# Two-layer hybrid backbone with routed experts: six modulations of layer 1 in layer 0's dispatch stretch, small first loads on GpSimd's queue

### What is the reference?

```python
mod = jnp.dot(jax.nn.silu(c), w_mod) + b_mod            # w_mod: 1024 x 6144 for each layer
mod_c = jnp.dot(jax.nn.silu(c_ctx), w_mod) + b_mod
sh1, sc1, g1, sh2, sc2, g2 = jnp.split(mod[:, None, :], 6, axis=-1)
h = modulate(rms_norm(x, norm1_g), sh1, sc1)            # x * (1 + scale) + shift; hc likewise
p = split_columns(jnp.dot(h, w_in))
# four mixers: retention, grouped attention, HGRN2, differential attention
x = x + g1 * jnp.dot(jnp.concatenate([o_ret, o_gqa, o_hg, o_df], axis=-1), w_out)
h2 = modulate(rms_norm(x, norm2_g), sh2, sc2).reshape(b * t, d)
y = routed_moe(h2, router_w, router_bias, moe_w_gate, moe_w_up, moe_w_down)
x = x + g2 * y.reshape(b, t, d)
```

### Which lines change?

Layer 0's 20 later modulations are split: 14 stay in slots between the mixers' steps, the last six (of layer 1) move behind the output projection: two ahead of the second norm's spread, one behind the transposes of h2, two behind the positions, one behind the index. SyncE loads the weights of the last four behind those of the second expert, and the first expert's weights come after them. The slots of the projections, the turns of the rotation and the output projection in layer 0 are renumbered. At the start, the sixteen small loads are issued by GpSimd once x has landed, SyncE no longer waits for them before it refills the ring, and the first modulation runs between the fourth and the fifth sum of squares.

```diff
+MOD_SIDE, MOD_LAST = MOD_LATER[:14], MOD_LATER[14:]
...
-        mods = [4, 5, 10, 11, 17, 18, 23] + [GQA_SLOT + x for x in (0, 4, 6, 8, 10, 12, 14, 16)] + [df + x for x in (0, 1, 3, 5, 6)]
+        mods = [4, 8, 21, 22, 23] + [GQA_SLOT + x for x in (2, 5, 10, 12, 14, 16)] + [df + x for x in (0, 2, 4)]
...
-        slots[df + (9 if L == 0 else 1) + f].append(("outp", f))
+        slots[df + (8 if L == 0 else 1) + f].append(("outp", f))
...
+LAST_MODS = {
+    "out": [("mod", 0), ("mod", 1)], "ss2b": [("modT", 0), ("modT", 1)], "h2t": [("mod", 2)],
+    "pos": [("mod", 3), ("modT", 2), ("mod", 4), ("modT", 3)],
+    "idx": [("modT", 4), ("mod", 5), ("modT", 5)]}
...
@@ sync
-            for dst, src in small:
-                sp.dma_start(dst, src).then_inc(sem("small_in"), 16)
-            sp.wait_ge(sem("first_in"), 16 * len(first))
-            sp.sem_inc(sem("first_ready"), 1)
-            sp.wait_ge(sem("small_in"), 16 * len(small))
-            sp.sem_inc(sem("small_ready"), 1)
...
-                load_dense(sp, L, RING if L == 0 else 0, 2 * len(DENSE[L]))
+                n_late = 2 * (len(MOD_LAST) - 2) if L == 0 else 0
+                load_dense(sp, L, RING if L == 0 else 0, 2 * len(DENSE[L]) - n_late)
...
-                load_expert(0, 0, None)
+                if L:
+                    load_expert(0, 0, None)
                 sp.wait_ge(sem("mix_read"), L + 1)
                 load_expert(1, 1, None)
+                if L == 0:
+                    load_dense(sp, L, 2 * len(DENSE[L]) - n_late, 2 * len(DENSE[L]))
+                    load_expert(0, 0, None)
...
@@ tensor
-                    pe.wait_ge(sem("first_ready"), 1)
+                    pe.wait_ge(sem("first_in"), 16 * FIRST_LOADS)
...
+                    ps = begin(0, "ss1")
+                    for k in range(KD):
+                        ins = square_sum(ps, "ss1", k, 0)
+                        if k == 3:
+                            pe.wait_ge(sem("cc_silu"), 1)
+                            modulation(0, 0)
+                    end(ins, (0, "ss1"))
...
+                late_modulation("out")
                 spread((L, "ss2b"), (L, "ss2"), 1, lo)
+                late_modulation("ss2b")
...
@@ gpsimd
+            pool.wait_ge(sem("x_in"), 16)
+            for dst, src in small:
+                pool.dma_start(dst, src).then_inc(sem("small_in"), 16)
             pool.wait_ge(sem("mean_sq"), 1)
```

More of the change, by code:

```diff
@@ L51 @@
 MOD_FIRST = 4
+FIRST_LOADS, SMALL_LOADS = 4, 16
 MOD_LATER = [(0, u) for u in range(MOD_FIRST, 12)] + [(1, u) for u in range(12)]
+MOD_SIDE, MOD_LAST = MOD_LATER[:14], MOD_LATER[14:]
 LEVELS = [0, 1, 2, 4, 8, 16, 32, 64]
@@ L137, in side_items @@
     if L == 0:
-        hg = [0, 1, 2, 3, 6, 7, 8, 9, 12, 13, 14, 15, 16]
-        late = [19, 20, 21, 22] + [GQA_SLOT + x for x in (1, 3, 5, 7)]
-        mods = [4, 5, 10, 11, 17, 18, 23] + [GQA_SLOT + x for x in (0, 4, 6, 8, 10, 12, 14, 16)] + [df + x for x in (0, 1, 3, 5, 6)]
-        gss = 8
+        hg = [0, 1, 2, 3, 5, 6, 7, 9, 10, 11, 13, 14, 15]
+        late = [17, 18, 19, 20] + [GQA_SLOT + x for x in (0, 3, 6, 8)]
+        mods = [4, 8, 21, 22, 23] + [GQA_SLOT + x for x in (2, 5, 10, 12, 14, 16)] + [df + x for x in (0, 2, 4)]
+        gss = 7
     else:
@@ L153, in side_items @@
     for n, f in enumerate(ROPED[3:7]):
-        slots[(14 if L == 0 else 15) + n].append(("rope", f))
+        slots[15 + n].append(("rope", f))
     for f in ROPED[7:]:
@@ L159, in side_items @@
         slots[GQA_SLOT + 3 + x].append(("osb", x))
-    for slot, lu in zip(mods, MOD_LATER):
+    for slot, lu in zip(mods, MOD_SIDE):
         slots[slot].append(("mod", *lu))
@@ L177, in dense_order @@
             order.append(item)
-    return order + [("out", L, i) for i in range(2)]
+    order += [("out", L, i) for i in range(2)]
+    return order + ([("mod", *lu) for lu in MOD_LAST] if L == 0 else [])
 DENSE = [dense_order(L) for L in range(LAYERS)]
@@ L227, in softmax_jobs, with last_mods, last_mod_jobs @@
     return jobs
+LAST_MODS = {
+    "out": [("mod", 0), ("mod", 1)], "ss2b": [("modT", 0), ("modT", 1)], "h2t": [("mod", 2)],
+    "pos": [("mod", 3), ("modT", 2), ("mod", 4), ("modT", 3)],
+    "idx": [("modT", 4), ("mod", 5), ("modT", 5)]}
+def last_mods(L, stage):
+    return [(what, *MOD_LAST[n]) for what, n in LAST_MODS[stage]] if L == 0 else []
+def last_mod_jobs(L, stage):
+    return [(lm, what, u) for what, lm, u in last_mods(L, stage)]
 def plan_jobs():
@@ L234, in plan_jobs @@
         segs, tts = segments(L), token_tiles(L)
-        jobs.append((L, "ss1"))
+        if L:
+            jobs.append((L, "ss1"))
         if L == 0:
-            for u in range(MOD_FIRST):
-                jobs += [(0, "mod", u)] + ([(0, "modT", u - 1)] if u else [(0, "ss1b")])
-            jobs.append((0, "modT", MOD_FIRST - 1))
+            jobs += [(0, "ss1"), (0, "mod", 0), (0, "mod", 1), (0, "modT", 0), (0, "ss1b"), (0, "mod", 2), (0, "modT", 1),
+                     (0, "mod", 3), (0, "modT", 2), (0, "modT", 3)]
         else:
@@ L255, in plan_jobs @@
         jobs += [(L, "out", 0), (L, "out", 1), (L, "ss2")] + [(L, "out", f) for f in range(2, KD)]
-        jobs.append((L, "ss2b"))
+        jobs += last_mod_jobs(L, "out") + [(L, "ss2b")] + last_mod_jobs(L, "ss2b")
         jobs += [(L, "router"), (L, "routerT")]
@@ L259, in plan_jobs @@
             jobs += [(L, "h2t", i, half) for half in range(2)]
-        jobs += [(L, "pos"), (L, "idx")]
+        jobs += last_mod_jobs(L, "h2t") + [(L, "pos")] + last_mod_jobs(L, "pos") + [(L, "idx")] + last_mod_jobs(L, "idx")
         for g in segs:
@@ L522, in _ @@
                      (norm1[:, :, :], A["norm1"])]
[L523 to L533, removed]
             for dst, src, name in early:
@@ L675, in _, with late_modulation @@
                 if L == 0:
-                    pe.wait_ge(sem("first_ready"), 1)
-                mean_squares("ss1", 0)
+                    pe.wait_ge(sem("first_in"), 16 * FIRST_LOADS)
+                def late_modulation(stage):
+                    for what, lm, u in last_mods(L, stage):
+                        if what == "mod":
+                            modulation(lm, u)
+                        else:
+                            mod_turn(lm, u)
                 if L:
+                    mean_squares("ss1", 0)
                     spread((L, "ss1b"), (L, "ss1"), 1, 0)
[L680 to L689, removed]
+                else:
+                    ps = begin(0, "ss1")
[5 more added lines that the diff above has]
+                    end(ins, (0, "ss1"))
+                    modulation(0, 1)
+                    mod_turn(0, 0)
+                    spread((0, "ss1b"), (0, "ss1"), 1, 0)
+                    modulation(0, 2)
+                    mod_turn(0, 1)
+                    modulation(0, 3)
+                    mod_turn(0, 2)
+                    mod_turn(0, 3)
+                    pe.wait_ge(sem("small_in"), 16 * SMALL_LOADS)
                 pe.wait_ge(sem("h_ready"), L * PER_LAYER["h_ready"] + KD)
@@ L894, in _ @@
                         end(ins, (L, "h2t", i, half))
+                late_modulation("h2t")
                 ps = begin(L, "pos")
@@ L904, in _ @@
                 end(ins, (L, "pos"))
+                late_modulation("pos")
                 ps = begin(L, "idx")
@@ L912, in _ @@
                 pe.sem_inc(sem("turned", L), 2)
+                late_modulation("idx")
                 for b in range(8):
-                    done = sum(1 for x in range(job_number[(L, "idx")] + 1) if x % 8 == b)
+                    done = sum(1 for x in range(job_number[(L, "yt", segs[0], 0)]) if x % 8 == b)
                     pe.wait_ge(free[b], done)
@@ L1045, in _ @@
                 if L == 0:
-                    act.wait_ge(sem("small_ready"), 1)
+                    act.wait_ge(sem("small_in"), 16 * SMALL_LOADS)
                     flat = lambda ap: ap.rearrange("p a b c -> p (a b c)")
@@ L1167, in _, with last_rows @@
                     head_square(x)
+                def last_rows(a, b):
+                    if L == 0:
+                        for lm, u in MOD_LAST[a:b]:
+                            mod_copy(lm, u)
                 squares(L, "ss2", lo, sem("x_mixed"), L * PER_LAYER["x_mixed"])
                 act.wait_ge(sem("mix_read"), L + 1)
+                last_rows(0, 2)
                 modulate(L, 1, segs, sem("h2_ready"))
@@ L1182, in _ @@
                     act.dma_start(dram[L]["h2"][i * P:(i + 1) * P, :], h2tok[i % 2]).then_inc(sem("h2_stored", i % 2), 16)
+                last_rows(2, len(MOD_LAST))
                 act.wait_ge(sem("one_hots"), L * PER_LAYER["one_hots"] + 1)
@@ L1237, in _ @@
             did, settle = st.did, st.settle
+            small = [
+                (rope[:, :, :], A["k_rope"]), (head_g[:, :, :], A["head_g"]), (dist[:, :, :, :], A["k_dist"]),
+                (decay_logit[:, :, :, :], A["decay"].partition_broadcast(P)),
```

(24 more changed lines are left out.)

### What does the profiler show before the change?

One profiled execution on the slowest core, in us unless ns is written; L12 is line 12 of the kernel. 1 busy time (PEld: TensorE's weight loads), 2 busy tenths in 40 slices (PEclk: granted clock), 3 DMA queues, 4 the chain that ended last, 5 costly groups with the idle time before them and its releaser, 6 DMA issues. The chain is left out here.

```text
span 2075.0 us, 28613 instructions
## 1 busy us (share of the span) xinstructions
PE 1645.9 (79%) x9586; PEld 892.1 (43%) x9586; DVE 536.2 (26%) x1317; ACT 406.8 (20%) x698; POOL 196.3 (9%) x249
## 2 busy tenths in 40 slices
PE   4899998899958887777775688988859877787784
PEld 3345554444524433333332544554545433333332
DVE  2253642254351100000000323543541100100012
ACT  1332242142221110100101321142321111010011
POOL 0033300000000000000001013201000000000001
PEclk9999998888969999999998698998969999999997
DMA  6922333382249999999995321121149999999993
GB/s 256 327 118 122 122 122 122 123 323 82 77 175 397 404 414 409 406 408 405 407 411 237 161 81 41 41 81 41 60 168 387 412 414 417 418 408 409 416 419 136
DMA packets 87677, 538.40 MB, mean 259 GB/s; under 512 B 13352, under 2 KB 14632, under 8 KB 27584
## 3 DMA queue, kind: packets, MB, share of 16 engines
q1 hardware_dynamic: 71616, 496.65, 59.2%
q0 software_dynamic: 9008, 28.35, 4.1%
q10 hardware_dynamic: 6992, 12.62, 1.6%
HBM read 511.33 MB, written 26.25 MB: 259 GB/s over the span
## 5 line engine op out<-in xcount | busy, mean ns | idle before, releaser
L613 PE MATMUL bank<-ring,featT 128*64 128x256 f32 (+1 forms) x2560 | 370.0, 435 | 98.5 <-DMA ring<-in_w_expert 70.5
L613 PEld LDWEIGHTS bank<-ring,featT 128*64 128x64 f32 x2560 | 176.6, 140 | 281.0 <-DMA ring<-in_w_expert 127.1
L613 PE MATMUL bank<-featT 128*64 128x512 f32 (+5 forms) x1248 | 251.7, 504 | 45.1 <-DVE featT L1902 23.4
L613 PE MATMUL bank<-hT,ring 128*128 128x512 f32 (+1 forms) x672 | 267.9, 557 | 18.6 <-ACT hT L1023 18.6
L1897 DVE TENSOR_TENSOR featT<-featT,bank 128x256 f32<-128x256 f32 x64 | 27.0, 421 | 860.2 <-PE bank L613 847.0
L613 PEld LDWEIGHTS bank<-hT,ring 128*128 128x128 f32 x672 | 132.2, 200 | 142.8 <-issue 127.1
L613 PEld LDWEIGHTS bank<-featT 128*64 128x64 f32 (+2 forms) x1248 | 99.9, 149 | 164.1 <-issue 76.1
L613 PE MATMUL bank<-ring,hT 128*128 128x512 f32 (+1 forms) x256 | 103.6, 559 | 0.0
L613 PE MATMUL bank<-scratch,featT 128*64 128x256 f32 x512 | 65.6, 401 | 40.0 <-DMA scratch<-in_w_expert 39.0
L613 PE MATMUL bank<-featT,ring 128*128 128x512 f32 (+1 forms) x256 | 91.2, 503 | 4.0 <-ACTq L1113 2.2
L613 PE MATMUL bank<-mats,sq 128*128 128x1 f32 (+1 forms) x376 | 59.6, 285 | 40.6 <-SPq L542 27.7
(11 more groups left out here) (226 smaller groups left out, 1684.3 us busy)
## 6 DMA issues: line engine op xcount, KB each, us to landing
ring<-in_w_expert SPq DMA_DIRECT2D x192, 1024.0 KB, 28.2
featT<-in_w_expert SPq DMA_DIRECT2D x96, 1024.0 KB, 28.6
ring<-in_w_mod SPq DMA_DIRECT2D x48, 1024.0 KB, 8.1
vtok<-in_w_expert SPq DMA_DIRECT2D x32, 1024.0 KB, 27.0
Wst<-in_w_expert SPq DMA_DIRECT2D x32, 1024.0 KB, 27.9
scratch<-in_w_expert SPq DMA_DIRECT2D x32, 1024.0 KB, 28.4
ring<-in_w_in SPq DMA_DIRECT2D x28, 1024.0 KB, 6.8
y_rows<-zeros POOLq DMA_DIRECT2D x1, 12288.0 KB, 48.7
```

Source lines behind the costliest of these rows:

```text
L613: return pe.matmul(out, lhsT, rhs, start=start, stop=stop, skip_group_check=True, **kw)
```

### How fast was the old version?

| | before |
|---|---|
| median of 3 runs | 2076.61 us (2074.26 to 2081.24) |
| profiled execution: its own time | 2076.79 us |
| profiled execution: span | 2075.0 us |
| PE busy | 1645.9 us (79%) |
| DVE, ACT, POOL busy | 536.2, 406.8, 196.3 us |
| DMA | 538.40 MB, mean 259 GB/s |
| first expert block of layer 0 begins | 617.0 us |

### What happened to the run time?

The edit saved 0.58% of the run time.

| | before | after |
|---|---|---|
| median (lowest to highest), 12 runs each | 2075.19 us (2071.53 to 2081.24) | 2064.24 us (2054.77 to 2072.87) |
| ratio, 95% interval | | 0.9942 (0.9924 to 0.9960), faster |
| profiled execution, span | 2075.0 us | 2062.8 us |
| PE busy; DMA mean | 1645.9 us; 259 GB/s | 1667.6 us; 261 GB/s |

The account below looks back on a forecast made before the run. It took TensorE's waits at the start, its nearly full attention stage and DMA's 410 GB/s in dispatch as limits, with the expert stream's bytes unchanged. Sum: 2076.6 - 13 - 14 + 4 = 2053.6 us, range 2042 to 2067.

Parts of the forecast that it names:

- its three terms: Start 13 us gained, layer 0's attention 14 us gained, dispatch 4 us lost.
- The start, 13 us: Start: sums of squares begin at about 11 us, not 27.70, with a modulation inside them; 13 us gained of 16 possible.
- The fear that GpSimd's issues would hold back its inverse root: Start: GpSimd's sixteen small-load issues may hold back its own inverse root a little; no separate size given.
- Layer 0's mixers, 14 us: Layer 0's attention: six modulations leaving give 11 us of 15, the mostly vanishing 5.0 us weight wait 3 us more.
- The dispatch stretch, a cost of 4 us: Output projection to first expert block: idle takes in four modulations; two at second norm cost 1.5 us, shared DMA 2.5 us.
- The strongest way to a slower kernel: Late weights hold back positions, index and first block; first expert's weights 15 us late; GpSimd's issues eat start gain: 2084 us.

Follow-up runs that it names:

- all eight profiles: One profile each of start alone, moves alone, turns behind the index and rows copied early; two each of the kernels before and after.
- A second pair: No edit: the kernels of before and after executed once more for their stages; 2073.93 and 2064.17 us.

### Why was the prediction right or wrong?

The prediction had the direction and its range held the time, but the gain is half of what it forecast: 12 us (8 to 16) instead of 23. One of its three terms came out as forecast, the second about half as large, and the cost that was taken off twice as large.

**The start, 13 us: right.** It said that TensorE, freed of SyncE's issues of sixteen small loads, would begin its sums of squares at about 11 us instead of 27.70 and keep 13 of the 16 us. It began at 10.78 us and the first projection matmul came 13.3 us earlier. With this half of the change alone the kernel took 2065.98 us against 2077.47 (ratio 0.9948, 0.9929 to 0.9967). **This is the main cause of the measured gain:** the other half alone, the six modulations moved, gave 0.9993 (0.9974 to 1.0012). The half at the start holds three edits (small loads on GpSimd, SyncE free of its wait for them, the first modulation between the sums of squares) that no run takes apart; the trace shows what the first two did, as the wait for SyncE to 27.70 us is gone. The 3.6 us that were not kept are the modulation inside the sums: it took 3.64 us there, and what it saved behind them was used up, as the next two took 3.64 and 2.82 us where before they took 1.92 each, and the turn and the spread behind them 1.5 us more. The fear that GpSimd's issues would hold back its inverse root did not come true; GpSimd waited 10.61 us for the mean. "DMA: Bandwidth & Descriptors" of the Trainium skill says, under "Issuing engines are not separate DMA queues", that issuing from several engines saves only the sequencer's time for it, which it calls usually small relative to the DMA. The trace agrees on what is saved, as the same sixteen loads kept SyncE's issue until 27.58 us before, while the DMA rate of the first 28 us was 362 GB/s before and 355 after; but that time was not small here, 20.3 us for sixteen issues.

**Layer 0's mixers, 14 us: mis-sized, 7 us.** It counted 15 us of TensorE's work for six modulations, took off 4 us for bubbles that they had only filled, and added 3 us for a 5.0 us wait for weights. That wait is indeed gone from TensorE's waits. In the first pair of profiles the stage became 13.9 us shorter, which looks like a hit and is in part luck: over all eight profiles the stage takes 482.4, 472.5 and 480.4 us with the old order (mean 478.5) and 468.5, 472.2, 472.4, 468.5 and 473.6 us with the new one (mean 471.0), so 7 us, with spreads of 10 and 5 us. Where the rest went, in means of the same profiles:

| TensorE in this stage | old order | new order | difference |
|---|---|---|---|
| busy with modulations and their turns (20, then 14) | 67.6 | 48.9 | -18.7 |
| busy with the other 1550 matmuls (1550 or 1551 on record) | 377.9 | 386.3 | +8.4 |
| idle | 33.0 | 35.8 | +2.8 |

The work that left was more than 15 us: a turn had been taken for 0.5 us, and the row that was read for it shows 1.05 us for one turn of eight matmuls. But the same 1550 matmuls then took longer, 376.3 to 379.5 us in the three profiles with the old order and 382.8 to 388.8 us in the five with the new one, and of the 5.0 us of weight wait that went, nothing is left in the idle time. The matmuls that wait for the softmax show both: with the old order 192 of them took 423 to 436 ns each behind 7.3 to 8.6 us of waits, in the two profiles of after 456 and 502 ns behind 12.7 us. So TensorE's slack in the softmax chain swallowed more than the 4 us that were taken off. That the granted clock is what makes these matmuls longer is likely, but not shown for the stage as a whole, where its mean was 0.92 to 0.94 with the old order and 0.91 to 0.93 with the new one.

"TensorE: Matmul & The Clock Gate" of the Trainium skill says in Part 1 that the slower clock is the default state and that activity releases it. The trace agrees so far: before the change, the granted clock was 0.50 (1.2 GHz) over the 3.65 us ahead of the first gathered rows, in which TensorE did nothing, and 1.00 (2.4 GHz) while it ran twelve matmuls of the output projection in 5.42 us. Sixteen matmuls of a modulation took 1.92 us with TensorE busy ahead of them and 3.64 us behind a wait of 4.08 us. What no run here explains is why the same twelve matmuls took 7.45 us, at a mean of 0.72, in the first profile after the change, behind the same 1.00 us wait.

**The dispatch stretch, a cost of 4 us: the step that failed.** It said that TensorE's idle 9.08 us before the index product and 7.47 us before the first gathered rows would take in four modulations at no cost, with 1.5 us for two more at the second norm and 2.5 us for sharing DMA. It cost 8 us (68.5, 69.9 and 68.6 us with the six modulations in their old slots; 78.2, 76.3 and 77.1 us with them moved), which is all that the mixers gained. By parts, in means of three profiles each, from the start of the last part of the output projection:

| part | without the moves | with them | difference | forecast |
|---|---|---|---|---|
| up to the positions product | 46.5 | 45.8 | -0.7 | +1.5 |
| from there to the index product | 11.2 | 17.0 | +5.8 | 0 |
| from there to the first expert block | 11.4 | 14.4 | +3.0 | +2.5 |

- *Up to the positions product: nothing lost.* In two of the three profiles with the moves it comes at 44.6 us, earlier than in any without them (46.1 to 47.3). The two modulations there fill a gap of 2.34 us with 3.64 us, and the spread and the router's products behind them run faster (7.83 instead of 9.62 us for the router's). In the first profile of after it came at 48.3 us, as the twelve matmuls and the two modulations ran slower in that execution (7.45 and 5.34 us).
- *From there to the index product: 5.8 us more, the main loss of the stretch.* It is 11.0 to 11.4 us in the three profiles without the moves and 16.9 to 17.2 us in the three with them. The idle time before the index was long enough for the modulations' own work, but not for what they wait for. TensorE waited 5.3 to 5.5 us ahead of the index: in one profile all of it at the turn of a modulation, for rows that ScalarE copies only behind its waits for stores of h2, in the other two 2.5 to 2.7 us there and 2.8 to 2.9 us for weights. ScalarE's waits for the stores grew from 0.90 and 0.59 us to 6.92 and 2.34 us, since the stores now share the DMA engines with the weights. The views of DMA issues show it, first before, then after (KB each, us to landing):

```profile
h<-featT ACTq DMA_DIRECT2D x2, 512.0 KB, 2.6
h<-scratch ACTq DMA_DIRECT2D x2, 512.0 KB, 2.7
```

```profile
h<-featT ACTq DMA_DIRECT2D x2, 512.0 KB, 8.3
h<-scratch ACTq DMA_DIRECT2D x2, 512.0 KB, 9.9
```

  With two modulations' rows copied ahead of those waits this part took 14.2 us, and with two turns moved behind the index 13.5 us. There the modulations still waited for their own weights, 3.0 us in the one, 2.6 and 4.1 us in the other. So about half of the loss goes with the wait for rows; what an earlier arrival of the weights would give was not run.
- *From the index to the first expert block: 1.3 to 5 us more.* Before, the first gather's rows landed 3.6 us after its issue, and were being transposed 3.7 us after it. With the loads running the gather took 7.1 to 8.6 us to land in four of five profiles. In the fifth, the first one of after, it landed in 3.6 us, and there SyncE's loads had thinned out just then, to 190 GB/s; the same program's gather took 7.8 us in its second profile, at 399 GB/s. The windows of the gather in these three executions, before, then first and second of after, show it in their last number, GB/s:

```profile
611.35:615.00 3.65, 0.00 (x0) 0.00 (x0) 2.16 (x4) 0.00 (x0) 1.98 (x2) 0.50 0.26 58
```

```profile
592.48:596.10 3.62, 2.50 (x16) 0.97 (x8) 2.51 (x6) 0.60 (x1) 1.99 (x2) 0.83 0.64 190
```

```profile
591.74:599.50 7.76, 2.11 (x12) 1.78 (x8) 2.50 (x6) 0.60 (x1) 1.99 (x2) 0.50 1.02 399
```

  That the loads are the reason follows from these and from the split into kernels with and without them; no kernel holds the loads back only for the gather. The two kernels that brought the index about 3 us closer to the positions product moved the first block by only 0.5 to 3 us: GpSimd issues the gather only when the last store of h2 has landed too, and in both that store, 8.4 and 8.7 us long, was now the later of the two and held the issue for 0.7 and 2.0 us. They took 2060.66 and 2060.99 us; neither is shown to differ from the changed kernel's 2064.24.

The strongest way to a slower kernel was that late modulations wait for their weights while TensorE in its fixed order holds back positions, index and first block, that the first expert's weights come late, and that GpSimd's issues are slow at the start. The first part came true for the index and the first block, not for the positions, and for rows as much as for weights. Its price was too high, as the first expert's own weights were in time (64 matmuls of the first block took 9.31 us, 9.77 before) and GpSimd was not slow.

What stays open: in the first pair of profiles layer 1, whose program is untouched, took 5.8 us longer. A second pair differed by 0.0 us (423.66 and 423.70), so most of that changes from execution to execution. Over all eight profiles it is 420.7 to 424.5 us without the moves and 423.7 to 426.6 with them, 2.7 us more in the mean; whether that is a cost of the change can't be told from so few.

### What carries over to other kernels?

Work moved into an engine's idle time costs what it waits for, not what it does: look up every transfer and every other engine's step between it and the next critical instruction of its queue. Putting that instruction first is the natural remedy; here it brought the index forward by about 3 us, and a gain in the kernel's time was not shown, as the next thing in the chain, a store, then held it. Ask the same of DMA: idle DMA ahead of a short critical transfer is worth something. Filling it with 20 MB of weights made the stores of 2.6 us take 8.3 to 9.9 us and the gather of 3.6 us mostly 7.1 to 8.6 us. At the start of a kernel, let a sequencer with nothing else to do issue the small loads, so that no wait of another engine stands behind them.

### What did the runs show that was not expected?

- The same program's mixers took 482.4 and 472.5 us in two executions, with 2031 and 2030 matmuls on record and TensorE busy 449.3 and 439.8 us at a mean granted clock of 0.92 and 0.94.
- With 18.7 us of modulations taken out of the mixers, the other 1550 matmuls there took 8.4 us more in sum.
- Sixteen small loads were issued by GpSimd in 8.7 us (0.6 us each, evenly), while SyncE, with six 1 MB loads queued ahead of them, had needed 20.3 us, single ones up to 6.21 us.
- The first gather of the same rows landed in 3.5 to 3.7 us with DMA otherwise nearly idle and in 7.1 to 8.6 us beside weight loads at 389 to 412 GB/s. In the first profile of after the loads had thinned out (190 GB/s) and it landed in 3.6 us; its transposes began only 1.4 us after that, and the profile names nothing that they waited for.
- With the index earlier, the first gather waited for the last store of h2 instead.
